# Neighbour differences of the recurrent projections on GpSimd instead of scaled rows on ScalarE

**Profile.** How to read it: one execution, slowest core, us unless ns; L and a number is a source line. 1 busy time by engine, 2 the same in 40 slices (tenths; PEclk the granted TensorE clock), 3 DMA queues, 4 the chain that set the end, 5 groups by cost and what they waited for, 6 DMA issues and landing times.

```text
span 1216.6 us, 24899 instructions
## 1 busy us (share of the span) xinstructions
PE 1145.7 (94%) x10359; PEld 958.3 (79%) x10359; DVE 613.5 (50%) x1384; ACT 513.4 (42%) x1039; POOL 434.3 (36%) x375
## 2 busy tenths in 40 slices
PE   3999999999899999999999999988999999999996
PEld 3988887889898998655699998965777787687862
DVE  5000002851727347788616439027875896345547
ACT  4223223962324432498724346343883522133221
POOL 5743483874635446301244434230015350000000
PEclk9999999999999999999999999999999999999998
DMA  7432243323122223200032223352002232100001
GB/s 214 145 105 83 91 138 104 77 65 82 61 70 70 95 80 104 69 1 2 30 111 70 71 70 122 105 156 70 2 2 70 70 105 88 53 20 4 4 2 69
DMA packets 73194, 89.61 MB, mean 74 GB/s; under 512 B 2001, under 2 KB 66650, under 8 KB 72954
## 3 DMA queue, kind: packets, MB, share of 16 engines
q1 hardware_dynamic: 70136, 78.65, 20.1%
q0 software_dynamic: 2416, 8.26, 2.8%
q10 hardware_dynamic: 530, 1.11, 0.4%
HBM read 83.75 MB, written 4.26 MB: 72 GB/s over the span
## 4 chain that ended last, share of the span: by engine, by line
PE 78%; DVE 10%; ACT 5%; POOL 2%; issue 2%; DMA 1%; ACTq 1%; DVEq 0%; POOLq 0%
PE bank L476 72%; PE bank L768 2%; ACT arena L1346 2%; POOL ring_parts L2621 1%; PE bank L678 1%; DVE stat L1866 1%; ACT ring_parts L1375 1%; PE bank L969 1%; DVE arena L1885 1%; DVE stat L1867 1%; DVE arena L1877 1%; ACT arena L1719 1%; ACT arena L1462 1%; DMA vrow<-in_final_norm_g 0%; DVE arena L2360 0%
## 5 line engine op out<-in xcount | busy, mean ns | idle before, releaser
L2621 POOL TENSOR_TENSOR ring_parts<-ring,ring_parts 128x512 fp32r<-128x512 f32 (+1 forms) x236 | 309.8, 1345 | 408.4 <-ACT ring_parts L1375 316.9
L476 PE MATMUL bank<-ring_parts,hT_parts 128*128 128x256 f32 x1536 | 309.1, 284 | 8.4 <-ACT hT_parts L1380 3.6
L476 PE MATMUL bank<-ring_parts,arena_parts 128*128 128x256 f32 x1344 | 290.8, 285 | 4.7 <-POOL hT_parts L2638 3.4
L476 PEld LDWEIGHTS bank<-ring_parts,hT_parts 128*128 128x128 f32 x1536 | 246.7, 191 | 10.3 <-POOL ring_parts L2621 3.7
L476 PE MATMUL bank<-hT_parts,ring_parts 128*128 128x512 f32 x692 | 231.7, 395 | 0.0
L476 PEld LDWEIGHTS bank<-ring_parts,arena_parts 128*128 128x128 f32 x1344 | 224.5, 192 | 7.4 <-POOL hT_parts L2638 3.8
L476 PE MATMUL bank<-arena_parts,ring_parts 128*128 128x512 f32 x652 | 226.7, 400 | 2.8 <-POOL ring_parts L2621 2.8
L1346 ACT ACTIVATE arena<-bank 128x512 f32<-128x512 f32 (+5 forms) x295 | 139.8, 541 | 188.9 <-PE bank L476 185.0
L476 PE MATMUL bank<-arena 64*64 64x64 f32 (+7 forms) x2288 | 178.5, 303 | 7.5 <-ACT arena L1719 2.9
L476 PEld LDWEIGHTS bank<-arena 128*64 128x64 f32 (+3 forms) x2288 | 120.1, 145 | 53.4 <-issue 19.5
L476 PEld LDWEIGHTS bank<-hT_parts,ring_parts 128*128 128x128 f32 x692 | 130.9, 189 | 30.6
(11 more groups left out here) (263 smaller groups left out, 1443.8 us busy)
## 6 DMA issues: line engine op xcount, KB each, us to landing
ring<-in_a_w_in SPq DMA_DIRECT2D x16, 1024.0 KB, 5.4
ring<-in_w_in SPq DMA_DIRECT2D x15, 1024.0 KB, 5.4
ring<-in_b_w_in SPq DMA_DIRECT2D x10, 1024.0 KB, 5.2
ring<-in_ple_w_gate SPq DMA_DIRECT2D x8, 1024.0 KB, 5.1
arena<-rpb_rows POOLq DMA_DIRECT2D x16, 256.0 KB, 3.5
ring<-in_a_w_out SPq DMA_DIRECT2D x4, 1024.0 KB, 5.3
ring<-in_b_w_out SPq DMA_DIRECT2D x4, 1024.0 KB, 5.1
ring<-in_w_out SPq DMA_DIRECT2D x4, 1024.0 KB, 5.0
```

The lines of the kernel that those rows point to most:

```text
L476: return nc.tensor.matmul(o, l, r, start=start, stop=stop)
L2621: nc.gpsimd.tensor_tensor(rounded(r), r, read_back(high_slot(n)[:, o:o + m // 4]), ALU.subtract)\
```

**Timings so far.**

| | before |
|---|---|
| time, median of 3 runs | 1215.7 us (1214.27 to 1218.79) |
| the profiled execution's own time | 1218.42 us |
| span of the profiled execution | 1216.6 us |
| TensorE (matmul) busy | 1145.7 us, 94% |
| DVE busy | 613.5 us, 50% |
| ScalarE busy | 513.4 us, 42% |
| GpSimd busy | 434.3 us, 36% |
| granted TensorE clock, mean | 0.986 |

**Reference program.**

```python
def rwkv7_mixer(p, shift_mu, w0, w_up, a0, a_up, k_k, k_a, r_k, gn_w, gn_b):
    prev = jnp.pad(p, ((0, 0), (1, 0), (0, 0)))[:, :-1]
    p = p + shift_mu * (prev - p)
    r, k, v, wd, ad = _split(p, (512, 512, 512, 64, 64))
    w = w0 + jnp.tanh(wd) @ w_up
    a = jax.nn.sigmoid(a0 + ad @ a_up)
    kk = heads(k * k_k)
    kk = kk / jnp.maximum(jnp.sqrt(jnp.sum(kk * kk, axis=-1, keepdims=True)), 1e-12)
    k = k * (1.0 + (a - 1.0) * k_a)
    ...            # a scan over 512 rows, per head
```

**Change tried.** GpSimd now writes the difference between the row before and the row itself, without a scale, into `dif`, each in its program order behind the `lower` of the same slice. DVE multiplies that difference by `mu` and adds `raw`. ScalarE's scaled copies and DVE's computation of `1 - mu` are gone. ScalarE's `fetch` keeps only its calls of `high`.

```diff
-        keep_mu = stat[:, 168:181]
...
             def fetch(ss):
                 for s in ss:
-                    m = RORD.index(s)
                     if s % 2 or s == 12:
                         high(HI[("R", s // 2)] + 2)
-                    evacuated(act, ("R", s))
-                    if m >= 2:
-                        act.wait_ge(S("R_mix"), m - 1)
-                    copy(dif[:, m % 2, :], raw[:, m % 3, 0:512], vcol("mu", s)).then_inc(S("R_dif"), 1)
...
-            TS(keep_mu, vcol("mu", 0, 13), -1.0, 1.0, ALU.mult, ALU.add).then_inc(S("R_keep"), 1)
-            dve.wait_ge(S("R_keep"), 1)
-
...
             def mix(s):
                 m = RORD.index(s)
                 dve.wait_ge(S("R_dif"), m + 1)
-                STT(dsts[s], raw[:, m % 3, 1:513], keep_mu[:, s:s + 1], dif[:, m % 2, :], ALU.mult, ALU.add)\
+                STT(dsts[s], dif[:, m % 2, :], vcol("mu", s), raw[:, m % 3, 1:513], ALU.mult, ALU.add)\
                     .then_inc(S("R_mix"), 1)
...
-            for s in RORD:
+            for m, s in enumerate(RORD):
                 if s % 2 or s == 12:
                     lower(HI[("R", s // 2)] + 2)
+                evacuated(pool, ("R", s))
+                if m >= 2:
+                    pool.wait_ge(S("R_mix"), m - 1)
+                nc.gpsimd.tensor_tensor(dif[:, m % 2, :], raw[:, m % 3, 0:512], raw[:, m % 3, 1:513], ALU.subtract)\
+                    .then_inc(S("R_dif"), 1)
```

**After the run.** The kernel now needs 0.60% more time.

| | before | changed |
|---|---|---|
| time, median of 8 runs each | 1215.73 us (1212.6 to 1218.79) | 1222.89 us (1218.77 to 1224.37) |
| ratio, 95% interval | | 1.0060 (1.0046 to 1.0075) |
| the profiled execution's own time | 1218.42 us | 1224.37 us |
| span of the profiled execution | 1216.6 us | 1222.6 us |
| TensorE (matmul) busy | 1145.7 us | 1147.7 us |

The changed kernel is slower by 7.2 us in this comparison. Medians and ratios are over executions in the fast state; one in the slow state, 1420.33 us at a granted clock of 0.754, is left out of experiment 2.

What follows compares the result with a forecast made beforehand. TensorE was taken as the bound, reached by the change through the key-norm product: 1215.7 us before, plus some 4.5 us of lateness and half a microsecond for hand-overs, gave 1220.7 us, range 1215.5 to 1228.

Steps and rivals of the forecast that it cites:

- its three cases: Whole kernel's time: faster by over 0.5% 0.04, within 0.5% 0.52, slower by over 0.5% 0.44.
- the delay: GpSimd's order before the key-norm product: slice 5 mixed 5.8 us late, the product some 4.5 us late.
- 3.0 us come back in the decay block: DVE's decay block behind slice 5: its first round, 5.3 us beside GpSimd, shortens like the next three, 2.3 us each.
- 2.3 us were to come back: Key scalings and squares before the product, 5.5 us before: without GpSimd beside them, about 2.3 us saved, an estimate.
- the half microsecond that was added for hand-overs: Added to the product's lateness of some 4.5 us, making the 5 us in the sum.
- The step that failed: TensorE behind the key-norm product: the sum 1215.7 + 5 has no term for a longer stretch there.
- DVE's slack behind the product: Later slices wait for GpSimd likewise, but DVE's later work has slack against the remaining projections; no time added.
- The rival, that DVE recovers the whole delay: DVE, free of GpSimd in decay block and scalings, recovers everything before the product: 1216 us; no separate chance given.

Runs made afterwards that it cites:

- experiment 2: Changed kernel with GpSimd's difference put ahead of the low parts for slices 5 and 7 alone: 1217.63 us against 1214.79, ratio 1.0024.

**Why the prediction was right, and what it missed.**

The prediction was 1220.7 us, 5 us slower, with a range of 1215.5 to 1228; 1222.89 us was measured, and its direction and its mechanism, differences that come late in GpSimd's program order, held. Of its three cases it gave "within 0.5%" 0.52 and "slower by over 0.5%" 0.44; the two comparisons gave 0.60% and 0.35%. That the 5 us came so near is in part luck, since errors offset each other: the delay was computed 1.4 us too long, a second loss of 3.2 us was not in it, and the last part of the kernel came out 1.0 to 1.7 us shorter.

**The main cause of the slowdown is the order of work on GpSimd.** It runs in program order, and the difference that DVE needs for a mix (the blend of a slice with its neighbour rows) stands behind the four passes that write the low part of a later weight half: the difference of slice 5 started at 937.40 us, as the passes begun at 932.44 ended. Slices 5 and 7 of the recurrent projection are mixed late, the squares of the keys come late, and TensorE starts the key-norm product, 32 matmuls of two columns that sum these squares, 3.1 us later, counted from the first slice's fetch (41.00 against 37.88 us). Three runs show it to be the order. With the kernel before, no pass added to GpSimd, but DVE's mixes made to wait for the same low parts, the product was 2.3 us late, the 80 instructions from it on took 1.6 us longer, and the time rose by 0.40% (0.28 to 0.53%). With the changed kernel and the differences of all slices put ahead of the low parts, the product was only 0.74 us late; with that done for slices 5 and 7 alone it was 1.1 us late, and the time 0.24% above the kernel before (0.08 to 0.40%). Putting all differences ahead did not bring the time back: it stayed 0.45% above (0.26 to 0.64%), and in its trace the stretch from the product on was still 1.6 us longer and TensorE waited 1.1 us for low parts later on. The remaining 0.7 to 0.8 us of lateness is not traced to a cause.

**The delay was computed too long.** The prediction had slice 5 mixed 5.8 us late; it was 5.45 (19.19 us after the first fetch, 13.74 before). It counted 1.3 us for a difference and 5.0 for the low parts; at slice 5 they took 1.05 and 5.01. It had 3.0 us come back in the decay block, DVE's four rounds of scale, scan and subtract between slices 5 and 6, which took 9.3 us in place of 12.3: right. The mix of slice 7 was to end 6.9 us late and ended 5.9 us late. From there to the product 2.3 us were to come back; 2.8 did, because the four scalings of the keys took 1.68 us without GpSimd beside them, 4.67 before. So the product, which was to start 4.5 us late, started 3.1 us late, and nothing in the trace answers to the half microsecond that was added for hand-overs.

**The step that failed is that everything behind the product was taken to last as before.** The 80 instructions of TensorE from the product on took 19.72 us where they had taken 16.50, since the granted clock fell earlier and for longer: 0.50 (1.2 GHz) over a whole stretch of 6 us and 0.70 over the next, where the two lowest stretches before had 0.82 and 0.90. This repeats: two profiles of the changed kernel gave 19.57 and 19.56 us from the product to TensorE's next transposes, two of the kernel before 16.34 and 16.34. It is half of the 6.35 us that the recurrent projections lost. The Trainium skill, "TensorE: Matmul & The Clock Gate", Part 1, says that the gate is set "based on how busy the PE has been recently". The traces agree only in part: in every kernel the fall comes within or just behind the product of two-column matmuls, but it came also where matmuls filled the whole wait of the kernel before and TensorE was recorded busy all through (a granted clock of 0.72 over 6 us).

**What exactly deepens the fall is open.** It is not the lateness by itself: with the kernel before and its product made 3.1 us late by matmuls and no wait, the stretch to the transposes was 16.23 us. It is not the length of the wait: with the changed kernel's wait of 3.9 us filled down to 0.66, the stretch was 19.55 and 19.56 us, though the kernel before had a wait of 0.77 and 16.34 us. Eight wide matmuls strewn among the two-column ones did not help: the clock fell as far. Nor does the length of the fall go with the wait. The kernel with all differences ahead of the low parts waited 1.3 us and the one with only the mixes delayed 3.0 us, and they had 17.9 and 18.0 us; the one with the differences of slices 5 and 7 alone put ahead waited 1.9 us and had 19.6. A late product together with a wait of any length stays as a rival that no run takes apart.

**DVE's slack behind the product was judged rightly.** DVE waited 5.7 and 6.0 us before the mixes of slices 1 and 3, and the stretch from the transposes to DVE's last operand for the Gram products, the next that TensorE makes from these slices, took 47.16 us in both kernels.

**Some time is gained at the end.** The part behind that last operand was 1.0 us shorter in the first pair of profiles of the changed kernel and the kernel before, and 1.7 us in the second; in about the last 21 us the granted clock was 0.87 and 0.88 in the changed kernel, 0.77 and 0.76 in the kernel before. That this belongs to the change is not shown: the kernel before with matmuls in TensorE's wait had 0.87 too, and was 0.7 us shorter there. Together, from the first slice to the end, the changed kernel is longer by 5.4 us in the first pair of profiles (6.35 - 0.97) and by 4.6 us in the second (6.34 - 1.74). The two measured differences, 7.2 and 3.5 us, lie around that; the part ahead of the first slice, which the change does not touch, ended anywhere from 913.2 to 919.3 us in single executions.

**The rival, that DVE recovers the whole delay, was half right.** DVE recovered 3.0 us in the decay block, then waited 4.1 us for the difference of slice 7 and was late again, and recovered 3.0 us in the scalings.

**What to carry to other kernels.**

Before work moves to an engine that looks idle, see what stands ahead of it in that engine's program order and when that can start: here a pass of 1.04 us arrived 5 us late since bulk work that nobody needed yet stood in front of it. Putting the short pass first for all slices is no cure by itself: the bulk work then waited for the pass's input, and TensorE waited 1.1 us for the bulk work. A delay of the busiest engine can cost more than its length: here 3.1 us of lateness came with a stretch made 3.2 us longer by a lower clock, though the same lateness, filled with matmuls in the kernel before, lengthened nothing behind it. So look at the granted clock behind such a delay, and in more than one profile.

**What the runs showed of the hardware.**

DVE and GpSimd slow each other, and DVE by more. A DVE mix of 128x512 took 0.75 us alone and 1.25 to 1.78 us beside GpSimd's passes, a scan 1.22 against 2.21, four scalings 1.68 against 4.67; GpSimd's difference took 1.04 us alone and up to 1.49 us, its four low-part passes 5.01 and up to 6.58 us. The Trainium skill, "SBUF — State Buffer", section "Who interferes with whom", says that a DVE instruction with two inputs in SBUF contends with a GpSimd instruction that reads SBUF; the mixes agree. The scalings, which read one tensor, were slowed as well; that sentence does not cover them.

The clock of TensorE behind one short product gave three lengths for the same instructions, about 16.3, 17.9 and 19.6 us, and each kernel that was profiled twice gave the same one twice. With two profiles of three kernels, that is a small sample, but it was not expected of something that at first looked like chance.
